# An encoder step with experts on one core: combination, norm and transposes taken in another order, and GpSimd adds in the last stage

## The chip, the core and the metric

The kernel runs on one core of one Trainium2 chip. The metric is device time in microseconds (us) of one execution. The kernel before has a median of 1436.46 us over three runs (1422.54, 1436.46 and 1446.48 us).

TensorE (PE) multiplies and transposes, VectorE (DVE) and ScalarE (ACT) do the elementwise work, GpSimd (POOL) issues gathers and some copies, SyncE (SP) issues most weight loads. Each engine has one program written out by hand and runs it strictly in order; they meet only on semaphores.

## The reference, cut to what matters

Two groups of tokens, a prompt of 512 and a sample of 32, go through two layers of width 1024. Layer 0 mixes by trailing means, layer 1 by attention over shared keys and values. Each layer ends in a mixture of 16 experts, of which each token uses two. What the change touches is the end of that mixture and, after layer 0, the projection behind it:

```python
y = sum over the token's two experts of combine[e] * (act_e @ w_down[e])
x = x + g2[:, None, :] * y                       # both layers end so
h = rms_norm(x, kv_norm) * (1 + scale) + shift   # only behind layer 0
proj = h @ w_kvf                                 # keys, values, forget logits
```

All of it is in float32.

## The kernel before, in words

The tokens are NT = 5 tiles: four of 128 prompt rows and one of the 32 sample rows (TS = 4). Experts write their rows to DRAM (`ys_d`); at the end of a layer GpSimd gathers them back, two rows per token, into `yg[:, t, 0, :]` and `yg[:, t, 1, :]` (L656 to L661, ten gathers, in the order of the tiles).

**Combination** (L1839 to L1851, inside `experts` of the vector program). ACT scales the first gathered row by its weight (L1325). DVE then does three instructions on 128 x 1024 elements: second row times its weight plus the first (L1843), times the gate (L1845), plus x (L1846), which counts `combined` up.

**Norm** of layer 0's result. ACT squares and sums a tile of x and takes the root (`square_root`, L1198 and L1200) behind a wait for `combined`. DVE takes the reciprocal, scales and shifts (`norm_tile`, L1557, L1558, L1561), which counts `h_ready` up. TensorE transposes the tile in two halves into banks pb[2] and pb[3] (`h_transposed`, L745), ACT copies the one (L1207), DVE the other (L1566).

The norm lags the combination by one tile on DVE in layer 0: with c for combination, n for norm and T for the copy of a transposed half, its order is c0 c1 n0 c2 T0 n1 c3 T1 n2 c4 T2 n3, and after the loop n4 T3 (L1863, L1864). ACT takes for each tile: scale, copy of the half of tile t-2, wait for `combined`, square and root of tile t-1.

**Projection.** `project(c)` (L1007) is one product of tile t with unit u of the weights (c = 5u + t): eight steps of the contraction, two instructions each, into pb[4 + c % 2]. The results are copied out by ACT where c is even and by DVE where it is odd (`copy_proj`). From c = 2 on, a product waits until the copy of product c-2 has freed its bank (L1019); products of unit 0 also wait for the copies of their own tile's transposes (L1015, L1016). TensorE's order is: transposes of tile 0, then for each t the transposes of tile t+1 and product t (L1022 to L1026). ACT's order behind the combination is: wait for all five combinations (L1340), root of tile TS (L1341), copy of tile 3's transposed half (L1342), then the copy of product 0 (L1386), of tile TS's half, of products 2 and 4.

At the end of layer 1 nothing follows the combination but the stores of x, one for each tile, which SP issues behind `combined` (L506 to L509); the last of them ends the kernel.

Of the kernel before, what the change touches and what calls it, by code (L numbers as in the profile page):

```python
# [12 lines left out]
def bass_yoco_stream_step(  # L13
# [7 lines left out]
    ALU, ACT, AX = mybir.AluOpType, mybir.ActivationFunctionType, mybir.AxisListType  # L21
# [72 lines left out]
    with ctx:  # L94
# [3 lines left out]
        def sem(name):  # L98
            return ctx.enter_context(nc.semaphore(name))
# [176 lines left out]
        yg_loaded = [sem(f"yg{i}_loaded") for i in range(NT)]  # L276
        combined = sem("combined")
        yg_scaled = sem("yg_scaled")
        out_stored = sem("out_stored")
        chain_v = sem("chain_v")  # L280
        chain_p = sem("chain_p")
# [234 lines left out]
        def _(pool):  # L516
# [91 lines left out]
            def dispatch(layer):  # L608
                b = layer * NE

                def load_x(v):

                    par = v % 2
                    g.indirect_dma_start(
                        out=xg[0:CAP[v], par, :], out_offset=None, in_=h_d[layer][:, :],
                        in_offset=bass.IndirectOffsetOnAxis(ap=idx[0:CAP[v], v:v + 1], axis=0)).then_inc(xg_loaded[par], 16)

                pool.wait_ge(idx_ready, layer + 1)
                pool.wait_ge(h_stored, 16 * NT * (layer + 1))
                load_x(0)  # L620
                load_x(1)
                if layer == 0:
                    load_ab(2)

                for v in range(NE):
                    if v + 2 < NE:
                        pool.wait_ge(E.tx, 2 * (b + v) + 2)
                        load_x(v + 2)
                    pool.wait_ge(E.ys_act, b + v + 1)
                    pool.wait_ge(E.ys_dve, b + v + 1)  # L630
                    if layer == 0 and v == 8:
                        for r0 in range(MAIN, YROWS, TP * P):
                            n = min(TP * P, YROWS - r0)
                            g.dma_start(ys_d[r0:r0 + n, :], x_prompt[0, 0:n, :]).then_inc(rows_filled, 16)
                    g.dma_start(ys_d[ROW0[v]:ROW0[v] + CAP[v], :], ysb[0:CAP[v], v % 2, :]).then_inc(y_stored[v % 2], 16)  # L635
                pool.wait_ge(pos_ready, layer + 1)
                n_ov = pool.value_load(tabi[0:1, NE + 2 * NOV:NE + 2 * NOV + 1], min_val=0, max_val=NOV)
                for par in range(2):
                    pool.wait_ge(y_stored[par], 16 * (NE // 2) * (layer + 1))
                pool.wait_ge(rows_filled, 16 * FILLS)  # L640
                with pool.If(n_ov > 0):
                    with pool.Fori(0, n_ov) as j:
                        row = pool.value_load(tabi[0:1, bass.ds(j + (NE + NOV), 1)], min_val=0, max_val=LEFT)
                        link_ov = g.tensor_copy(idxo[:, :], idx[:, bass.ds(j + NE, 1)])
                        link_ov.then_inc(ov_i[layer], 1)
                        pool.wait_ge(ov_i[layer], j + 1)
                        pool.sem_inc(passed_pool, 1)
                        g.indirect_dma_start(
                            out=xg[:, 0, :], out_offset=None, in_=h_d[layer][:, :],
                            in_offset=bass.IndirectOffsetOnAxis(ap=idxo[:, 0:1], axis=0)).then_inc(ov_x[layer], 16)  # L650
                        pool.wait_ge(ov_act[layer], 4 * j + 4)
                        pool.wait_ge(ov_dve[layer], 3 * j + 3)
                        g.dma_start(ys_d[bass.ds(row + MAIN, P), :], ysb[:, 0, :]).then_inc(ov_y[layer], 16)
                        pool.wait_ge(ov_y[layer], 16 * j + 16)

                for t in range(NT):  # L656
                    for r in range(2):
                        g.indirect_dma_start(
                            out=yg[0:rows[t], t, r, :], out_offset=None, in_=ys_d[:, :],
                            in_offset=bass.IndirectOffsetOnAxis(ap=posi[0:rows[t], r, t:t + 1], axis=0),  # L660
                        ).then_inc(yg_loaded[t], 16)  # L661

            dispatch(0)
            load_ab(3)
# [52 lines left out]
        def _(pe):  # L717
# [37 lines left out]
            def h_transposed(idx, stage_no, t):  # L755
                transposes(h, idx, lambda t: pe.wait_ge(h_ready, NORM_DONE[stage_no] - NT + t + 1), by_stride, [t])
# [234 lines left out]

            def tile_times_unit(bank, t, w):

                for k in range(KC):
                    if t < TP:
                        last = T.matmul(bank[:, :], hT[:, k, col[t]:col[t] + P], w[:, k * 512:(k + 1) * 512],  # L998
                                        start=(k == 0), stop=(k == KC - 1))
                        continue  # L1000
                    for j in range(4):
                        last = T.matmul(bank[32 * j:32 * j + DEC, 0:P], hT[:, k, SEQ:TOK],
                                        w[:, k * 512 + j * P:k * 512 + (j + 1) * P],
                                        start=(k == 0), stop=(k == KC - 1), tile_position=(0, 32 * j))
                return last

            def project(c):  # L1007

                u, t = divmod(c, NT)
                w = ring[:, u % 2, :]  # L1010
                if t == 0:
                    pe.wait_ge(slot_loaded[u % 2], 16 * (before_proj[u % 2] + u // 2 + 1))
                if u in (0, 4):
                    turn = (1 if u == 0 else 2) * NT + t + 1
                    pe.wait_ge(tr_act, turn)  # L1015
                    pe.wait_ge(tr_dve, turn)  # L1016
                if c >= 2:

                    pe.wait_ge((proj_act, proj_dve)[c % 2], c // 2)  # L1019
                tile_times_unit(pb[4 + c % 2], t, w).then_inc(proj_done, 1)  # L1020

            h_transposed(1, 2, 0)  # L1022
            for t in range(NT):
                if t + 1 < NT:
                    h_transposed(1, 2, t + 1)
                project(t)  # L1026
            narrow_product(2, (0, 1), 1, partT_f, f_done)
            for c in range(NT, 2 * NT):
                project(c)
# [131 lines left out]
        def _(act):  # L1161
# [33 lines left out]
            def square_root(n, t):  # L1195

                r = rows[t]
                A.activation(h[0:r, t, :], x[0:r, t, :], ACT.Square, accum_out=ssq[0:r, t:t + 1]).then_inc(squares, 1)  # L1198
                act.wait_ge(squares, NT * (n - 1) + t + 1)
                A.activation(rstd[0:r, t:t + 1], ssq[0:r, t:t + 1], ACT.Sqrt, scale=1.0 / D,  # L1200
                             bias=eps[0:r, :]).then_inc(root_ready, 1)
# [60 lines left out]
            def experts(layer):  # L1262
# [60 lines left out]
                for t in range(NT):  # L1323
                    act.wait_ge(yg_loaded[t], 32 * (layer + 1))
                    A.activation(yg[0:rows[t], t, 0, :], yg[0:rows[t], t, 0, :], ACT.Copy,  # L1325
                                 scale=wts[0:rows[t], 0, t:t + 1]).then_inc(yg_scaled, 1)
                    if layer == 0:
                        if t >= 2:
                            copy_transposed(1, hT, [t - 2])
                        if t:  # L1330
                            act.wait_ge(combined, t)
                            square_root(3, t - 1)

            route(0)
            store_ada(4)
# [3 lines left out]
            experts(0)  # L1339
            act.wait_ge(combined, NT)  # L1340
            square_root(3, TS)  # L1341
            copy_transposed(1, hT, [TP - 1])  # L1342

            def copy_proj(c, dst):

# [27 lines left out]
            def proj(*cs):  # L1373
                for c in cs:
                    copy_proj(c, (kk, vv, qq))
# [8 lines left out]
                copy_transposed(4, qT, tiles)  # L1384

            proj(0)  # L1386
            copy_transposed(1, hT, [TS])
            proj(2, 4)
            copy_partials(2, (0, 1), partT_f)

            act.wait_ge(f_abs, 1)
# [112 lines left out]
        def _(dve):  # L1504
# [277 lines left out]
            def experts(layer):  # L1782
# [53 lines left out]
                dve.wait_ge(g_loaded, (80, 144)[layer])  # L1836
                if layer == 0:
                    scale_ready(2)
                for t in range(NT):  # L1839
                    r, s = rows[t], t // TP  # L1840
                    dve.wait_ge(yg_scaled, NT * layer + t + 1)
                    y0, y1 = yg[0:r, t, 0, :], yg[0:r, t, 1, :]
                    link(V.scalar_tensor_tensor(out=y0, in0=y1, scalar=wts[0:r, 1, t:t + 1], in1=y0,  # L1843
                                                op0=ALU.mult, op1=ALU.add))
                    link(V.tensor_tensor(y0, y0, mod[0:r, 2, s, :], ALU.mult))  # L1845
                    V.tensor_tensor(x[0:r, t, :], x[0:r, t, :], y0, ALU.add).then_inc(combined, 1)  # L1846

                    if layer == 0 and t >= 2:
                        copy_transposed(1, hT, [t - 2])
                    if layer == 0 and t:  # L1850
                        norm_tile(2, 3, t - 1)  # L1851

            pick(0)
            places(0)
# [273 lines left out]
```

## Time and profile before

| | |
|---|---|
| three runs | 1422.54, 1436.46, 1446.48 us |
| the profiled execution | 1439.3 us, its span 1437.7 us |
| mean granted TensorE clock | 0.897 of full speed |
| busy share of the span | PE 81%, PEld 44%, DVE 32%, ACT 17%, POOL 10% |
| chain that ended last | PE 71%, DVE 14%, DMA 7%, issue 3% |
| combination, norm and product stage of layer 0 | about 545 to 640 us |
| combination at the end of layer 1 | 1416.67 to 1435.28 us |

Start times count from the start of the span. PE is TensorE's products, PEld its weight loads. An instruction's line can be that of a helper: L745 is every transpose of a 128-row tile by stride, L998 every step of a projection. A row of the timeline shows start, duration, engine, line, operation, the tiles written and read, and in brackets the idle time just before it with what ended it. The granted clock (PEclk) is 1.00 at 2.4 GHz and 0.50 at 1.2 GHz.

### The profile page before, as it was taken

The page shows a single profiled execution, that of the slowest core. Times are in us where ns is not written, and L with a number is a line of the kernel's source. Part 1 is how long each engine was busy: PE and PEld are TensorE (multiplying, and loading weights), DVE is VectorE, ACT ScalarE, POOL GpSimd, SP SyncE. Part 2 cuts the span into 40 slices and gives each one's busy share as a digit, 9 for nine tenths or more (in the row PEclk, how much of TensorE's full clock was granted, in tenths as well). Part 3 has the DMA queues.
Part 4 walks back from the last instruction along what each step waited for, and adds up shares of the span by engine and source line. Part 5 has one row for each costly group of instructions (what it writes and reads, how often), then busy time and mean ns, then how long its engine had stood idle before and what let it go on. Part 6 is the DMA issues. An engine that isn't in the chain of part 4 may idle for free.

```text
span 1437.7 us, 15209 instructions
## 1 busy us (share of the span) xinstructions
PE 1159.8 (81%) x5484; PEld 633.6 (44%) x5484; DVE 463.1 (32%) x1085; ACT 240.3 (17%) x541; POOL 137.5 (10%) x234
## 2 busy tenths in 40 slices
PE   2528857999989974999995888778962999999990
PEld 0016532444434432444554777655432444444440
DVE  3043662011100117264136667322357001111105
ACT  2002100111100114211122444221120001111101
POOL 4100001001010002000002000111000000110002
PEclk9768778999999996999997999878985999999995
DMA  9996769999999963312515000645141799999955
GB/s 362 404 394 253 299 249 343 409 413 414 409 397 410 413 240 123 111 59 62 184 59 158 6 0 0 199 114 201 59 183 34 270 365 385 413 406 407 403 186 194
DMA packets 69301, 359.00 MB, mean 250 GB/s; under 512 B 9693, under 2 KB 11181, under 8 KB 54346
## 3 DMA queue, kind: packets, MB, share of 16 engines
q1 hardware_dynamic: 44800, 285.79, 50.4%
q0 software_dynamic: 17920, 66.33, 13.8%
q10 hardware_dynamic: 6538, 6.31, 1.3%
q8 instruction: 27, 0.44, 0.1%
q14 instruction: 16, 0.13, 0.0%
HBM read 333.78 MB, written 28.56 MB: 252 GB/s over the span
## 4 chain that ended last, share of the span: by engine, by line
PE 71%; DVE 14%; DMA 7%; issue 3%; ACTq 2%; ACT 2%; POOL 1%; DVEq 0%; POOLq 0%; SPq 0%
PE pb L812 17%; PE pb L998 16%; PE pb L854 9%; PE pb L816 7%; PE pb L862 3%; PE pb L1092 2%; PE pb L806 2%; PE pb L745 2%; DMA gainb<-in_norm_g_dram 2%; DMA adab<-in_ada_b_dram 1%; DMA h<-h_d,idx 1%; DMA ada_d<-stage 1%; PE pb L1137 1%; DVE ring L2005 1%; PE pb L1069 1%
## 5 line engine op out<-in xcount | busy, mean ns | idle before, releaser
L812 PE MATMUL pb<-ring,h 128*128 128x512 f32 x576 | 259.5, 600 | 3.5 <-DVE h L1790 2.5
L998 PE MATMUL pb<-ring,hT_raw 128*128 128x512 f32 x512 | 225.4, 598 | 1.3 <-DVE hT_raw L1566 0.8
L812 PEld LDWEIGHTS pb<-ring,h 128*128 128x128 f32 x576 | 106.9, 192 | 125.2 <-issue 124.0
L998 PEld LDWEIGHTS pb<-ring,hT_raw 128*128 128x128 f32 x512 | 97.0, 192 | 116.7 <-issue 115.6
L1804 DVE COPY hT_raw<-pb 128x512 f32<-128x512 f32 (+1 forms) x32 | 22.1, 692 | 339.4 <-PE pb L854 203.2
L854 PE MATMUL pb<-ring,hT_raw 128*128 128x512 f32 x288 | 128.0, 597 | 0.0
L731 PE MATMUL pb<-ring,cT 128*32 128x512 f32 x448 | 67.0, 739 | 58.8 <-DMA ring<-in_ada_w_dram 25.0
L816 PE MATMUL pb<-ring,h 128*64 128x256 f32 x896 | 106.0, 384 | 0.0
L854 PEld LDWEIGHTS pb<-ring,hT_raw 128*128 128x128 f32 x288 | 53.6, 190 | 67.6 <-issue 67.6
L816 PEld LDWEIGHTS pb<-ring,h 128*64 128x64 f32 x896 | 60.6, 137 | 42.2 <-issue 14.5
L1799 DVE TENSOR_TENSOR h<-pb,h 128x512 f32<-128x512 f32 (+1 forms) x32 | 18.4, 575 | 157.5 <-PE pb L812 115.9
L635 POOL DMA_DIRECT2D ys_d<-hT_raw x32 | 18.2, 569 | 521.0 <-DVE hT_raw L1804 521.0
L1092 PE MATMUL pb<-ring 128*128 x320 | 47.9, 283 | 18.8 <-DVE ring L2020 18.8
L745 PE MATMUL pb<-ident,h 128*128 128x128 f32 (+1 forms) x160 | 28.0, 325 | 42.0 <-DVE h L1561 31.8
L1283 ACT ACTIVATE hT_raw<-pb 128x512 f32<-128x512 f32 (+1 forms) x32 | 16.1, 504 | 272.6 <-PE pb L843 272.6
L731 PEld LDWEIGHTS pb<-ring,cT 128*32 128x32 f32 x448 | 15.4, 126 | 103.0 <-DMA ring<-in_ada_w_dram 33.8
L1092 PEld LDWEIGHTS pb<-ring 128*128 128x128 f32 x320 | 42.3, 198 | 25.2 <-DVE ring L2020 22.5
L862 PE MATMUL pb<-ring,hT_raw 128*64 128x512 f32 x224 | 51.2, 598 | 1.0 <-issue 1.0
L1288 ACT ACTIVATE hT_raw<-pb 128x512 f32<-128x512 f32 (+1 forms) x32 | 19.0, 594 | 182.0 <-PE pb L854 94.1
L806 PEld LDWEIGHTS pb<-ident,h 128*128 128x128 f32 x256 | 33.5, 194 | 32.8 <-issue 26.1
L806 PE MATMUL pb<-ident,h 128*128 128x128 f32 x256 | 36.7, 289 | 13.3 <-DMA h<-h_d,idx 12.3
L745 PEld LDWEIGHTS pb<-ident,h 128*128 128x128 f32 (+1 forms) x160 | 23.5, 200 | 51.7 <-DVE h L1561 37.3
(322 smaller groups left out, 1309.5 us busy)
## 6 DMA issues: line engine op xcount, KB each, us to landing
ring<-in_w_gate_dram SPq DMA_DIRECT2D x32, 2048.0 KB, 11.9
ring<-in_w_up_dram SPq DMA_DIRECT2D x32, 2048.0 KB, 12.6
ring<-in_w_down_dram SPq DMA_DIRECT2D x32, 2048.0 KB, 13.7
ring<-in_ada_w_dram SPq DMA_DIRECT2D x24, 2048.0 KB, 10.4
ys_d<-hT_raw POOLq DMA_DIRECT2D x18, 512.0 KB, 8.0
ring<-in_kv_ada_w_dram SPq DMA_DIRECT2D x4, 2048.0 KB, 13.2
ring<-in_w_kvf_dram SPq DMA_DIRECT2D x4, 2048.0 KB, 8.9
mod<-ada_d POOLq DMA_DIRECT2D x14, 512.0 KB, 6.5
```

Of the source, the lines that this page charges most:

```text
L731: last = T.matmul(bank[32 * j:32 * j + 32, :], cT[:, 2 * u + k, :], w[:, k, j, :], start=(u == 0 and k == 0), stop=(u == 3 and k == 1), ti ...
L745: last = T.transpose(pb[2 + b][:, c * P:c * P + rows[t]], half_cols(src, t, 4 * b + c), ident[0:rows[t], 0:rows[t]])
L806: last = T.transpose(pb[half][:, c * P:(c + 1) * P], xg[:, par, 4 * half + c:D:KC], ident[:, :])
L812: return T.matmul(bank[:, :], xgT[:, par, k, :], w[:, k * DE:(k + 1) * DE], start=(k == 0), stop=(k == KC - 1))
L816: last = T.matmul(bank[HALF * a:HALF * a + HALF, 0:n], xgT[:, par, k, 0:HALF], w[:, k * DE + n * a:k * DE + n * a + n], start=(k == 0), st ...
L854: last = T.matmul(pb[5 + half][:, :], hactT[:, k, :], w[:, k * D + 512 * half:k * D + 512 * half + 512], start=(k == 0), stop=(k == KE - 1))
L862: last = T.matmul(pb[5][HALF * a:HALF * a + HALF, :], hactT_f[:, t0:t0 + HALF], w[:, k * D + 512 * a:k * D + 512 * a + 512], start=(k == 0 ...
L998: last = T.matmul(bank[:, :], hT[:, k, col[t]:col[t] + P], w[:, k * 512:(k + 1) * 512], start=(k == 0), stop=(k == KC - 1))
L1092: last = T.matmul(pb[6 + n % 2][:, 0:HD], PT[:, n % 2, c * P:(c + 1) * P], vv[:, c, bass.ds(j * 2 * HD + s * HD, HD)], start=(c == 0), sto ...
L1288: A.activation(ysb[0:m, par, 0:512], pb[5][0:m, :], ACT.Copy).then_inc(S.ys_act, 1)
L1799: V.tensor_tensor(hact[:, 0:n], pb[4][:, 0:n], sg[:, 0:n], ALU.mult).then_inc(S.hact, 1)
L1804: V.tensor_copy(ysb[0:P if big else HALF, par, 512:1024], src).then_inc(S.ys_dve, 1)
```

## The change

Four pieces. DVE's order in layer 0 becomes c0 n0 c1 T0 n1 c2 T1 n2 c3 T2 n3 c4, then as before n4 T3: each norm stands straight behind its own combination. TensorE transposes tile t+1 in the middle of product t, behind the fourth of its eight steps, instead of ahead of it. ACT copies product 0 ahead of tile 3's transposed half and product 2 ahead of tile TS's half. In layer 1, for tiles 2 to 4, ACT also scales the second gathered row, GpSimd adds the two, and DVE is left with the gate and the addition to x.

```diff
+        yg_summed = sem("yg_summed")
...
+                if layer == 1:
+                    for t in range(2, NT):
+                        pool.wait_ge(yg_scaled, NT + 2 + 2 * (t - 1))
+                        g.tensor_tensor(out=yg[0:rows[t], t, 0, :], in0=yg[0:rows[t], t, 0, :],
+                                        in1=yg[0:rows[t], t, 1, :], op=ALU.add).then_inc(yg_summed, 1)
...
-            def tile_times_unit(bank, t, w):
+            def tile_times_unit(bank, t, w, midway=None):
                 for k in range(KC):
+                    if midway is not None and k == KC // 2:
+                        midway()
...
-            def project(c):
+            def project(c, midway=None):
...
-                tile_times_unit(pb[4 + c % 2], t, w).then_inc(proj_done, 1)
+                tile_times_unit(pb[4 + c % 2], t, w, midway).then_inc(proj_done, 1)
             h_transposed(1, 2, 0)
             for t in range(NT):
-                if t + 1 < NT:
-                    h_transposed(1, 2, t + 1)
-                project(t)
+                project(t, (lambda: h_transposed(1, 2, t + 1)) if t + 1 < NT else None)
...
+                    elif t >= 2:
+                        A.activation(yg[0:rows[t], t, 1, :], yg[0:rows[t], t, 1, :], ACT.Copy,
+                                     scale=wts[0:rows[t], 1, t:t + 1]).then_inc(yg_scaled, 1)
...
             square_root(3, TS)
-            copy_transposed(1, hT, [TP - 1])
...
             proj(0)
+            copy_transposed(1, hT, [TP - 1])
+            proj(2)
             copy_transposed(1, hT, [TS])
-            proj(2, 4)
+            proj(4)
...
-                for t in range(NT):
+                def combine(t):
...
+                    if layer == 0 or t < 2:
+                        dve.wait_ge(yg_scaled, NT * layer + t + 1)
+                        link(V.scalar_tensor_tensor(out=y0, in0=y1, scalar=wts[0:r, 1, t:t + 1], in1=y0,
+                                                    op0=ALU.mult, op1=ALU.add))
+                    else:
+                        dve.wait_ge(yg_summed, t - 1)
                     link(V.tensor_tensor(y0, y0, mod[0:r, 2, s, :], ALU.mult))
                     V.tensor_tensor(x[0:r, t, :], x[0:r, t, :], y0, ALU.add).then_inc(combined, 1)
-                    if layer == 0 and t >= 2:
-                        copy_transposed(1, hT, [t - 2])
-                    if layer == 0 and t:
-                        norm_tile(2, 3, t - 1)
+                if layer == 1:
+                    for t in range(NT):
+                        combine(t)
+                    return
+                combine(0)
+                norm_tile(2, 3, 0)
+                combine(1)
+                for t in range(2, NT):
+                    copy_transposed(1, hT, [t - 2])
+                    norm_tile(2, 3, t - 1)
+                    combine(t)
```

## Rows read from the trace of the kernel before

**Rows 1.** The page's chain of waits, shares of the span by engine.

```profile
PE 71%; DVE 14%; DMA 7%; issue 3%; ACTq 2%; ACT 2%; POOL 1%; DVEq 0%; POOLq 0%; SPq 0%
```

**Rows 2.** Timeline of layer 0's combinations and norms: start, duration, engine, line.

```profile
545.26 1.28 DVE L1843 SCALAR_TENSOR_TENSOR ring<-ring,wts 128x1024 f32<-128x1024 f32 x1 [9.49 <-ACT ring L1325]
547.84 1.23 DVE L1846 TENSOR_TENSOR x<-x,ring 128x1024 f32<-128x1024 f32 x1
549.10 1.06 ACT L1198 ACTIVATE h<-x 128x1024 f32<-128x1024 f32 x1 [0.86 <-DVE x L1846]
550.26 1.28 ACT L1200 ACT_TABLE_LOAD   x1
551.56 0.29 ACT L1200 ACTIVATE rstd<-ssq,eps 128x1 f32<-128x1 f32 x1
552.70 0.15 DVE L1557 RECIPROCAL rstd<-rstd 128x1 f32<-128x1 f32 x1
554.21 1.23 DVE L1561 TENSOR_TENSOR h<-h,mod 128x1024 f32<-128x1024 f32 x1
555.35 1.28 DVE L1843 SCALAR_TENSOR_TENSOR ring<-ring,wts 128x1024 f32<-128x1024 f32 x1
...
559.18 0.69 DVE L1566 COPY hT_raw<-pb 128x512 f32<-128x512 f32 x1
...
562.43 1.28 DVE L1843 SCALAR_TENSOR_TENSOR ring<-ring,wts 128x1024 f32<-128x1024 f32 x1
578.78 1.21 DVE L1561 TENSOR_TENSOR h<-h,mod 32x1024 f32<-32x1024 f32 x1
```

**Rows 3.** The same timeline: TensorE's transposes and products, ACT's two copies.

```profile
562.57 1.97 PE L745 MATMUL pb<-ident,h 128*128 128x128 f32 x8 [5.11 <-DVE h L1561]
579.60 1.04 PE L745 MATMUL pb<-ident,h 128*128 128x128 f32 x8
580.24 0.60 ACT L1207 ACTIVATE hT_raw<-pb 128x512 f32<-128x512 f32 x1 [4.42 <-PE pb L745]
580.73 0.59 ACT L1349 ACTIVATE ring<-pb 128x512 f32<-128x512 f32 x1
581.47 7.10 PE L998 MATMUL pb<-ring,hT_raw 128*128 128x512 f32 x16 [0.82 <-DVE hT_raw L1566]
596.56 1.95 PE L1002 MATMUL pb<-ring,hT_raw 128*32 128x128 f32 x64
```

**Rows 4.** Stretches: length, busy time of PE, PEld, DVE, ACT, POOL, granted clock, DMA.

```profile
571.85:579.60 7.75, 7.75 (x25) 3.92 (x24) 6.80 (x11) 3.26 (x7) 0.00 (x0) 1.00 0.00 0
...
425.64:433.13 7.49, 0.00 (x1) 0.01 (x1) 0.69 (x1) 1.07 (x2) 1.53 (x2) 0.73 0.92 322
433.13:436.00 2.87, 2.87 (x10) 2.35 (x11) 0.42 (x1) 0.39 (x1) 0.00 (x0) 0.51 1.05 444
```

**Rows 5.** Timeline: a product of 16 instructions that began on the slow clock.

```profile
1113.67 9.55 PE L812 MATMUL pb<-ring,h 128*128 128x512 f32 x16 [2.46 <-DVE h L1790]
```

**Rows 6.** Timeline of the end of layer 1.

```profile
1421.29 1.15 ACT L1325 ACTIVATE ring<-ring,wts 128x1024 f32<-128x1024 f32 x1 [1.62 <-DMA ring<-ys_d,posi]
1422.96 1.23 DVE L1846 TENSOR_TENSOR x<-x,ring 128x1024 f32<-128x1024 f32 x1
1424.41 1.15 ACT L1325 ACTIVATE ring<-ring,wts 128x1024 f32<-128x1024 f32 x1 [1.96 <-DMA ring<-ys_d,posi]
1434.07 1.21 DVE L1846 TENSOR_TENSOR x<-x,ring 32x1024 f32<-32x1024 f32 x1
```

**Rows 7.** One line's instructions, shortest, median and longest in ns.

```profile
L2010 DVE SCALAR_TENSOR_TENSOR bands<-bands x64: 218/220/669, 782.5 to 904.1; 128x1 f32<-128x1 f32 x64
```

**Rows 8.** Timeline of the attention stage: a GpSimd copy and DVE beside it.

```profile
785.92 0.67 DVE L2010 SCALAR_TENSOR_TENSOR bands<-bands 128x1 f32<-128x1 f32 x1
785.97 0.62 POOL L700 COPY gainb<-ring 128x512 f32 x1 [3.71 <-DVE bands L2005]
787.33 0.22 DVE L2010 SCALAR_TENSOR_TENSOR bands<-bands 128x1 f32<-128x1 f32 x1
```

More of the change, by code:

```diff
@@ L1838, in experts @@
                     scale_ready(2)
-                for t in range(NT):
+                def combine(t):
                     r, s = rows[t], t // TP
-                    dve.wait_ge(yg_scaled, NT * layer + t + 1)
                     y0, y1 = yg[0:r, t, 0, :], yg[0:r, t, 1, :]
-                    link(V.scalar_tensor_tensor(out=y0, in0=y1, scalar=wts[0:r, 1, t:t + 1], in1=y0,
-                                                op0=ALU.mult, op1=ALU.add))
+                    if layer == 0 or t < 2:
[4 more added lines that the diff above has]
+                        dve.wait_ge(yg_summed, t - 1)
                     link(V.tensor_tensor(y0, y0, mod[0:r, 2, s, :], ALU.mult))
                     V.tensor_tensor(x[0:r, t, :], x[0:r, t, :], y0, ALU.add).then_inc(combined, 1)
-                    if layer == 0 and t >= 2:
-                        copy_transposed(1, hT, [t - 2])
-                    if layer == 0 and t:
-                        norm_tile(2, 3, t - 1)
+                if layer == 1:
[9 more added lines that the diff above has]
+                    combine(t)
             pick(0)
```

## The prediction

> **What bounds the kernel now.** I read the page's chain of waits first: TensorE holds 71% of it, DVE 14% [rows 1]. The change sits in two of the places where DVE holds it, so next I read two timelines.
>
> In layer 0 DVE works without a pause from the first combination at 545.26 on [rows 2]. The first norm ends at 554.21 + 1.23 = 555.44, and tile 0's transposes follow [rows 2]. Tile 1's transposes stand ahead of product 0 and wait 5.11 us for tile 1's norm until 562.57, so product 0 starts only behind them, at about 564.5 (562.57 + 1.97) [rows 3]. From there TensorE hardly stops: product 2 starts at 581.47 and the sample tile's product at 596.56. The 0.82 us wait ahead of product 2 carries DVE's name, but by the code it is ACT's copy of product 0, which stands behind the copy of tile 3's half: 580.73 + 0.59 = 581.32 [rows 3].
>
> At the end of layer 1 DVE is the chain: from tile 1's end at 1422.96 + 1.23 = 1424.19 it goes to 1434.07 + 1.21 = 1435.28 [rows 6]. Only the last store follows.
>
> **DVE's new order in layer 0.** Nothing is added to DVE, but the lag goes that hid ACT's root. A combination takes 549.07 - 545.26 = 3.81. Then ACT squares and sums (549.10 to 550.26, 1.16) and takes the root (0.29); with handovers of 0.03 and 0.04 that is 1.52 from combination to reciprocal. From the reciprocal it is 552.70 to 555.35, 2.65, until DVE can start the next combination, and 2.74 until the norm's end [rows 2]. The copy of a transposed half (0.69) fits into the 1.52. So a tile's turn is 3.81 + 1.52 + 2.65 = 7.98, against 562.43 - 555.35 = 7.08 before [rows 2].
>
> Tile 0 pays more: before its first root ACT loads a table (1.28), under combination 1 so far. Now DVE waits for it: reciprocal at 551.56 + 0.29 + 0.04 = 551.89, norm 0 at 554.63 (0.8 earlier than before), combination 1 from 554.54, then 562.5, 570.5 and 578.5. Norms 1 to 3 end at 562.6, 570.6 and 578.6, combination 4 at 582.3, norm 4 at 582.3 + 1.52 + 2.74 = 586.6 (before: 578.78 + 1.21 = 579.99 [rows 2]).
>
> **TensorE and ACT in layer 0.** Product 0 no longer waits for norm 1. It starts when DVE has copied tile 0's half, behind combination 1 (554.54 + 3.81 = 558.35, + 0.69): about 559.15, 5.4 us earlier. It starts on the slow clock, as such a product did elsewhere: 9.55 [rows 5]. At full clock it is 7.10 [rows 3]. With tile 1's transposes amid it (1.0, from the 1.04 [rows 3]) it ends at 569.7, product 1 with tile 2's at 577.7. Norms 1 and 2 are in time; DVE copies tile 1's half at 566.4, after the transposes.
>
> Product 2 then needs its bank, so ACT's copy of product 0. The change puts that copy ahead of tile 3's half, but not ahead of the two lines before: the wait for all five combinations and the sample tile's root. With combination 4 at 582.3 and 1.49 for handover, square and root, ACT copies from 583.8 to 584.4, and product 2 starts at 584.6 (0.15 behind the copy, as 581.32 to 581.47 [rows 3]). That is 3.1 later than 581.47, behind a pause of about 7 us.
>
> Behind it three things differ from before. Tile 3's transposes now fall inside product 2 (+1.0). The pause costs clock: after an empty stretch of 7.49 the granted clock was 0.51 for the next 2.87 [rows 4]; the price of such a restart lies between 1.0 (transposes of 1.97 for 1.04 [rows 3]) and 2.45 (9.55 for 7.10 [rows 3, 5]). I take 2.0, nearer to the product, since a product is what runs here. Tile 3's halves are copied by 591.8 and DVE's copy of product 1, now behind norm 4 and tile 3's half, by 592.6, under product 2's second half, so product 3 does not wait. Sum: 3.1 + 1.0 + 2.0 = **+6.1 us** at the sample tile's product, 4.1 to 6.6 by the clock's ends (nothing for it at the least), and 0.8 more if slow transposes make DVE wait for tile 1's half.
>
> Later work moves along: SP's next weight load (behind the fifth product) and GpSimd's loads for the next norm (behind norm 4) shift by as much as their users, and from here to the attention TensorE follows product on product, with nothing to give back.
>
> **Layer 1.** ACT's three extra scalings cost 1.15 each, under DVE's work: tile 2's second row is ready at 1421.29 + 2.3 = 1423.6, tile 3's at 1426.7, tile 4's at 1429.0 [rows 6]. DVE drops 3 x 1.24, GpSimd gains three additions that the trace nowhere shows. Nothing else is queued on GpSimd; SP's stores wait for DVE alone. The nearest row is GpSimd's copy of 512 elements, 0.62 [rows 8]: 1.23 for 1024 is the lower end, and 2.46, both inputs read one after the other, the upper. I take 2.4, as an addition reads twice what the copy reads.
>
> Would they run beside DVE? The trace says no. DVE's one-column instruction with two operands in SBUF takes 0.22; beside a GpSimd copy it took 0.67 (785.92 to 786.59) and ended with the copy (785.97 + 0.62) [rows 8]. It runs 64 times, longest 669 ns [rows 7]. All of DVE's instructions in the combination read two SBUF tiles. If each excludes GpSimd's addition, the rest is a sum: from 1424.19, 3 x 2.4 + 6 x 1.23 = 14.6 gives 1438.8, **+3.5 us**. With 1.23 for an addition it is +0.0, with 2.46 +3.7.
>
> The Trainium skill, "SBUF — State Buffer", section "Who interferes with whom", states that a DVE instruction with two SBUF inputs and a GpSimd one that reads SBUF shut each other out for the whole instruction; the rows above agree for a copy, no row shows an addition. By the skill's "GPSIMD Engine Reference", section "Performance versus the Vector engine", 2048 elements take 4497 ns, so an estimate of 2.25 for an addition here; by it layer 1 would come to +3.0. It speaks against giving GpSimd two-input work at all.
>
> **Sum.** 6.1 + 3.5 = +9.6 us. On the profiled execution (1439.3, span 1437.7) that is 1448.9; that execution stands 2.8 above the median, so on the median of 1436.46 it is **1446 us**.
>
> **Rivals.**
> *The early start is kept.* If ACT frees bank 4 before product 1 ends at 577.7, TensorE never pauses: product 2 with transposes ends at about 585.7, product 3 and the sample's transposes bring the sample tile's product to 593.9, 2.7 before 596.56. With +3.5 that is +0.8, 1437, no slower. For it: the 5.4 us are real. Against: ACT's copy would have to start by 577.0, so combination 4 to end by 575.5, and my DVE chain ends it at 582.3. Chance 0.1.
> *GpSimd adds beside DVE.* Then each tile costs DVE 2.46 and follows its sum: with 2.4 an addition, sums at 1426.0, 1429.1 and 1431.5, end at 1434.0, -1.3; with 1.23, -2.4. Total +4.8, 1441. Against it the 0.67. Chance 0.14.
> *The delay is absorbed,* by a wait behind the projections that no longer costs. Then layer 1 alone remains, +3.5: 1440. Against: 71% of the chain is TensorE [rows 1]. Chance 0.13.
> *TensorE stays slow.* If transposes amid the products keep the granted clock at 0.5 until product 3 is done, each of the four products takes about twice its 7.10 instead: +28 in place of the 2.0 for the restart and of what product 0's own slow start costs inside the pause, 1472, slower. It decides from where the clock does not rise after product 0. Against: eight transposes and most of a product in one stretch were granted 1.00 [rows 4]. Chance 0.03.
>
> **How the numbers follow.** The forecast has 0.6; by itself it spans +4.1 to +11.1 (0.8 for tile 1's half, 3.7 for the adds), 1441 to 1448. The rivals reach down to 1437. The runs of before lie from 14 below to 10 above their median, which counts for more than any of these: a median of such runs can be off by some 8 either way. So 1431 to 1456. A difference of 2%, 29 us, is about what a measurement of this kernel can tell from no change; and only the last rival comes near it. Faster 0.01, same 0.95, slower 0.04 (the last rival, and the forecast's upper end with an unlucky set of runs).
>
> **What would show it.** Right: DVE idle before each reciprocal of layer 0, 2.8 us the first time and 0.8 later; TensorE's product 0 at about 559, a pause of some 7 us ahead of product 2 that ends with ACT's copy, and a granted clock of 0.5 behind it; in layer 1 DVE's instructions drawn out to the ends of GpSimd's additions. Wrong: no pause ahead of product 2, GpSimd's additions of under 1.3, or DVE's instructions at 1.23 beside them.

## The result and the profile after

The kernel after the change took 1448.87 us in the median of six runs (1442.06 to 1455.05), the kernel before beside it 1438.39 (1422.54 to 1446.48): +10.5 us. The profiled execution took 1447.47 us, its span 1445.9 against 1437.7, +8.2. The ratio of that comparison is 1.0131, interval 1.0088 to 1.0174, about twice the 0.7% that was forecast. The ratio compares, for each kernel, only the runs within 1.5% of its own fastest, which leaves out the two longest of before's six (1446.38 and 1446.48) and none of after's, so that 1448.87 is set against 1430.19 instead of 1438.39: 18.7 us, of which 8.2 come from those two. A second comparison of the same two kernels, below, gives 1.0006 (0.9960 to 1.0051). The two intervals do not meet, so at least one of them measures something besides the change. What makes runs of one kernel differ so much, the experiments had to show.

**Layer 0.** Timeline of the kernel after, DVE and ACT: start, duration, engine, line. L1855 is the combination's first instruction (L1843 before), L1567 the reciprocal, L1357 ACT's copy of a product (L1349 before), L1204 and L1206 square and root. Behind them stands the one wait of this kind in the kernel before, ahead of tile 3's reciprocal.

```profile
544.32 1.28 DVE L1855 SCALAR_TENSOR_TENSOR ring<-ring,wts 128x1024 f32<-128x1024 f32 x1 [9.69 <-ACT ring L1331]
549.32 1.28 ACT L1206 ACT_TABLE_LOAD   x1
550.94 0.16 DVE L1567 RECIPROCAL rstd<-rstd 128x1 f32<-128x1 f32 x1 [2.82 <-ACT rstd L1206]
558.94 0.16 DVE L1567 RECIPROCAL rstd<-rstd 128x1 f32<-128x1 f32 x1 [0.82 <-ACT rstd L1206]
566.94 0.16 DVE L1567 RECIPROCAL rstd<-rstd 128x1 f32<-128x1 f32 x1 [0.94 <-ACT rstd L1206]
574.94 0.16 DVE L1567 RECIPROCAL rstd<-rstd 128x1 f32<-128x1 f32 x1 [0.94 <-ACT rstd L1206]
580.15 1.21 DVE L1860 TENSOR_TENSOR x<-x,ring 32x1024 f32<-32x1024 f32 x1
581.40 1.05 ACT L1204 ACTIVATE h<-x 32x1024 f32<-32x1024 f32 x1 [6.49 <-DVE x L1860]
582.78 0.57 ACT L1357 ACTIVATE ring<-pb 128x512 f32<-128x512 f32 x1
```

```profile
574.48 0.17 DVE L1557 RECIPROCAL rstd<-rstd 128x1 f32<-128x1 f32 x1 [0.71 <-ACT rstd L1200]
```

DVE, which waited for ACT's root once before (0.71), now waits for it ahead of every reciprocal, 2.82 the first time, when the table is loaded, then under 1 for tiles 1 to 3 and 1.39 for the sample tile. The reciprocals of the first four tiles stand exactly 8.00 apart. The last combination ends at 581.36, ACT squares and takes the root, and only then (582.78) copies product 0. TensorE shows the rest. The same timeline, TensorE's rows (L751 transposes, L1006 products, L1010 the sample tile's product):

```profile
558.27 5.33 PE L1006 MATMUL pb<-ring,hT_raw 128*128 128x512 f32 x8 [2.56 <-DVE hT_raw L1576]
563.44 1.04 PE L751 MATMUL pb<-ident,h 128*128 128x128 f32 x8
564.32 7.03 PE L1006 MATMUL pb<-ring,hT_raw 128*128 128x512 f32 x16
571.18 1.04 PE L751 MATMUL pb<-ident,h 128*128 128x128 f32 x8
572.07 3.60 PE L1006 MATMUL pb<-ring,hT_raw 128*128 128x512 f32 x8
583.50 6.37 PE L1006 MATMUL pb<-ring,hT_raw 128*128 128x512 f32 x8 [7.83 <-ACT ring L1357]
589.70 1.05 PE L751 MATMUL pb<-ident,h 128*128 128x128 f32 x8
590.59 7.03 PE L1006 MATMUL pb<-ring,hT_raw 128*128 128x512 f32 x16
602.17 1.95 PE L1010 MATMUL pb<-ring,hT_raw 128*32 128x128 f32 x64
```

Product 0 starts 13.95 behind the first combination. TensorE then works through products 0 and 1 with the transposes amid them, and stops for 7.83 in front of product 2; the row names ACT's copy. What the pause costs beside its length stands in the granted clock (stretches of the kernel after: length, busy time of PE, PEld, DVE, ACT, POOL, clock, DMA):

```profile
575.67:583.50 7.83, 0.01 (x1) 0.04 (x1) 6.23 (x9) 1.92 (x4) 0.00 (x0) 0.69 0.00 0
583.50:587.50 4.00, 4.00 (x5) 1.82 (x6) 2.08 (x2) 0.00 (x0) 1.59 (x3) 0.50 0.02 5
591.00:602.00 11.00, 11.00 (x32) 5.05 (x30) 1.37 (x3) 0.88 (x2) 0.00 (x0) 1.00 0.29 86
```

The granted clock was 0.50 behind the pause, and product 2's first half took 6.37 where product 1's second half took 3.60. From first combination to the sample tile's product it is 57.85 us, against 51.30 before [rows 2, 3]. Of the 6.55 between them, 2.97 is product 2's later start (39.18 behind the first combination, for 36.21), 0.89 the transposes inside it (589.70 to 590.59), and the rest, 2.69, the restart.

**End of layer 1.** Timeline of the kernel after (L666 GpSimd's addition, L1859 and L1860 what is left to DVE of tiles 2 to 4):

```profile
1428.56 1.23 DVE L1860 TENSOR_TENSOR x<-x,ring 128x1024 f32<-128x1024 f32 x1
1429.08 2.91 POOL L666 TENSOR_TENSOR ring<-ring 128x1024 f32<-128x1024 f32 x1 [2.28 <-ACT ring L1340]
1432.02 3.37 DVE L1859 TENSOR_TENSOR ring<-ring,mod 128x1024 f32<-128x1024 f32 x1 [2.24 <-POOL ring L666]
1434.27 3.31 POOL L666 TENSOR_TENSOR ring<-ring 32x1024 f32<-32x1024 f32 x1
1435.42 3.25 DVE L1860 TENSOR_TENSOR x<-x,ring 128x1024 f32<-128x1024 f32 x1
1438.59 1.21 DVE L1859 TENSOR_TENSOR ring<-ring,mod 128x1024 f32<-128x1024 f32 x1
1442.22 1.21 DVE L1860 TENSOR_TENSOR x<-x,ring 32x1024 f32<-32x1024 f32 x1
```

All three additions, shortest, median and longest in ns:

```profile
L666 POOL TENSOR_TENSOR ring<-ring x3: 2340/2912/3309, 1429.1 to 1434.3; 128x1024 f32<-128x1024 f32 x2, 32x1024 f32<-32x1024 f32 x1
```

The two engines take turns. DVE's instruction of 1432.02 lasts 3.37 where DVE's instructions of this size lasted 1.23 before [rows 6]: GpSimd's second addition, which starts at 1431.96, runs until 1434.30 (it lasts 2.34, the shortest of the three). GpSimd's third starts at 1434.27 and ends only at 1437.58, 2.19 behind the end of that DVE instruction at 1435.39. DVE's next one starts at 1435.42 and ends 1.09 behind GpSimd, at 1438.67. The stage, from the first combination (1422.27) to the last addition's end (1443.43), takes 21.16, against 18.61 before.

The whole difference of the two profiles is then told: -0.94 at the first combination of layer 0 (544.32 for 545.26), +6.55, -0.01 between the sample tile's product and layer 1's first combination (820.10 for 820.11), +2.55, together +8.15 of the 8.2.

### The profile page after: what moved, and what is told of

The parts are those of the page before. It is cut to its first block, busy times and chain, and to the rows that moved or that the text cites. A ratio compares the mean times of both kernels' runs of the same rounds, so it can differ in the third digit from the quotient of the medians.

```text
span 1445.9 us, 15212 instructions
## 1 busy us (share of the span) xinstructions
PE 1162.2 (80%) x5484; PEld 630.0 (44%) x5484; DVE 463.8 (32%) x1082; ACT 243.8 (17%) x544; POOL 145.7 (10%) x237
## 4 chain that ended last, share of the span: by engine, by line
PE 70%; DVE 14%; DMA 7%; issue 3%; ACT 2%; ACTq 2%; POOL 1%; DVEq 0%; POOLq 0%
PE pb L818 17%; PE pb L1006 15%; PE pb L860 9%; PE pb L822 7%; PE pb L868 3%; PE pb L1098 2%; PE pb L812 2%; PE pb L751 2%; DMA adab<-in_ada_b_dram 2%; DMA gainb<-in_norm_g_dram 2%; DMA ada_d<-stage 1%; DMA h<-h_d,idx 1%; DVE h L1568 1%; PE pb L1075 1%; PE pb L1143 1%
## 5 line engine op out<-in xcount | busy, mean ns | idle before, releaser
L1006 PE MATMUL pb<-ring,hT_raw 128*128 128x512 f32 x512 | 229.7, 606 | 10.8 <-ACT ring L1357 7.8
L1006 PEld LDWEIGHTS pb<-ring,hT_raw 128*128 128x128 f32 x512 | 98.0, 195 | 128.9 <-issue 128.7
L860 PE MATMUL pb<-ring,hT_raw 128*128 128x512 f32 x288 | 128.0, 597 | 0.0
L737 PE MATMUL pb<-ring,cT 128*32 128x512 f32 x448 | 70.0, 766 | 56.9 <-DMA ring<-in_ada_w_dram 24.8
L1098 PE MATMUL pb<-ring 128*128 x320 | 47.6, 281 | 18.7 <-DVE ring L2041 18.7
L751 PE MATMUL pb<-ident,h 128*128 128x128 f32 (+1 forms) x160 | 27.1, 318 | 36.2 <-DVE h L1571 26.1
L812 PEld LDWEIGHTS pb<-ident,h 128*128 128x128 f32 x256 | 33.6, 194 | 32.8 <-issue 25.9
L1453 ACT ACTIVATE ring<-ring,bands 128x128 f32<-128x128 f32 (+1 forms) x64 | 35.9, 562 | 60.2 <-DVE bands L2031 60.2
```

The lines of the kernel that those rows point to most:

```text
L737: last = T.matmul(bank[32 * j:32 * j + 32, :], cT[:, 2 * u + k, :], w[:, k, j, :], start=(u == 0 and k == 0), stop=(u == 3 and k == 1), ti ...
L751: last = T.transpose(pb[2 + b][:, c * P:c * P + rows[t]], half_cols(src, t, 4 * b + c), ident[0:rows[t], 0:rows[t]])
L812: last = T.transpose(pb[half][:, c * P:(c + 1) * P], xg[:, par, 4 * half + c:D:KC], ident[:, :])
L860: last = T.matmul(pb[5 + half][:, :], hactT[:, k, :], w[:, k * D + 512 * half:k * D + 512 * half + 512], start=(k == 0), stop=(k == KE - 1))
L1098: last = T.matmul(pb[6 + n % 2][:, 0:HD], PT[:, n % 2, c * P:(c + 1) * P], vv[:, c, bass.ds(j * 2 * HD + s * HD, HD)], start=(c == 0), sto ...
L1453: A.activation(S_sb[:, n % 4, 0:w], S_sb[:, n % 4, 0:w], ACT.Exp, bias=mx[:, n, 2:3], accum_out=rs[:, n, 0:1]).then_inc(at_exp, 1)
```

## The experiments

Theory: the change costs what these two stages show, and nothing else. Rivals: the delay of layer 0 is absorbed; GpSimd adds beside DVE; or, after the first ratio, another 9 us lie where one pair of profiles does not show them. From each profile four times are read off the same way as above. Of copy_early, dead_adds, dead_fills, before_b and before_c there is one run each, the profiled one, so of them only the profile is read:

| kernel | first expert starts | first combination to sample tile's product | end of layer 1 | span |
|---|---|---|---|---|
| before | 233.75 | 51.30 | 18.61 | 1437.7 |
| after | 232.36 | 57.85 | 21.16 | 1445.9 |
| whole_again | 233.15 | 57.76 | 21.22 | 1446.1 |
| layer0_only | 219.30 | 57.95 | 18.61 | 1433.5 |
| layer1_only | 223.32 | 51.74 | 21.18 | 1429.2 |
| old_dve_order | 218.99 | 49.54 | 18.84 | 1423.1 |
| copy_early | 227.82 | 50.86 | 21.20 | 1433.1 |
| dead_adds | 218.42 | 51.49 | 24.78 | 1427.9 |
| dead_fills | 227.98 | 52.10 | 18.62 | 1431.1 |
| all_early | 237.02 | 46.30 | 18.62 | 1437.3 |
| before_b | 217.09 | 51.47 | 18.62 | 1421.7 |
| before_c | 234.17 | 51.60 | 18.62 | 1440.8 |
| held_loads | 223.04 | 51.69 | 18.63 | 1424.7 |
| all_early_held | 224.00 | 46.73 | 18.62 | 1428.3 |

The stretch between the two stages, from the sample tile's product to layer 1's first combination, is not in the table. It takes 820.09 to 820.14 in before's three profiles, 820.10 in after, and 816.88 to 824.38 over all fourteen.

**The same pair again.** No edit.

> The whole change once more, five rounds beside the kernel before. The profiles of the two kernels differ by 8.2 us of span: +6.55 in layer 0's stage, +2.55 at the end of layer 1, -0.94 ahead of both. Theory (the two stages are all there is): 0.5 to 0.8% slower, +8 to +11 us. Rival (another 9 us lie somewhere that one pair of profiles does not show): 1.1 to 1.6% slower, as the first comparison's 1.0131.

Median 1445.29 of 12 runs against 1436.89 of 35: +8.4 us, 0.6%, as the theory had it. The ratio is 1.0006 (0.9960 to 1.0051), which neither expected. The change's twelve runs fall into a low group (four, 1428.06 to 1431.92) and a high one (eight, 1442.14 to 1453.87), and a middle value of a few such runs jumps by 10 us with the side of the gap that it falls on. The stages repeat within 0.1 us.

**Layer 0's part alone.** The edit is against the change; the comments are added here, and longer lines are cut with dots.

```diff
-                if layer == 1:                      # GpSimd's additions
-                    for t in range(2, NT): ...
...
-                    elif t >= 2:                    # ACT's second scaling
-                        A.activation(yg[0:rows[t], t, 1, :], ...)
...
-                    if layer == 0 or t < 2:         # DVE
+                    if True:
...
-                    else:
-                        dve.wait_ge(yg_summed, t - 1)
```

> The change without its part in layer 1 (DVE does all three instructions of every tile there, GpSimd and ACT add nothing). Theory (ACT's late copy of product 0): from the first combination to the sample tile's product 57.9 us in layer 0, as in the whole change, against 51.3 before; end of layer 1 as before (18.6 us); +6.5 us in all. Rival (the delay of layer 0 is absorbed later): within 2 us of before.

57.95 and 18.61: the delay is that of the whole change, and nothing absorbs it up to the attention. The last long product of the projections on the chain of waits starts 156.86 behind the sample tile's product, here (744.98) as in the kernel before (753.42). Behind it this profile is longer, not shorter: its stretch to layer 1 is the 824.38, 4.3 more than in the change, which has the same code there. Median 1441.64 against 1436.89, +4.8; ratio 1.0035 (0.9996 to 1.0075).

**Layer 1's part alone**, on the kernel before: the lines of the change for GpSimd, ACT and DVE there.

> The kernel before with the change's part in layer 1 alone: ACT scales the second row, GpSimd adds for tiles 2 to 4. Theory (GpSimd's additions and DVE's instructions exclude each other): the end of layer 1 takes 21.2 us instead of 18.6, +2.5 us in all. Rival (they run beside each other): 17.3 us, -1.3.

51.74 and 21.18: +2.6 in its stage, as the theory had it, and not -1.3. In the runs' time it doesn't show: median 1436.51 against 1436.89, ratio 1.0001 (0.9963 to 1.0039, which holds +2.6 us too).

**DVE's old order** under the rest of layer 0's part.

```diff
-                combine(0)
-                norm_tile(2, 3, 0)
-                combine(1)
-                for t in range(2, NT):
-                    copy_transposed(1, hT, [t - 2])
-                    norm_tile(2, 3, t - 1)
-                    combine(t)
+                for t in range(NT):
+                    combine(t)
+                    if t >= 2:
+                        copy_transposed(1, hT, [t - 2])
+                    if t:
+                        norm_tile(2, 3, t - 1)
```

> Layer 0 of the change with DVE's order put back alone (c0 c1 n0 c2 T0 n1 ...): TensorE's transposes stay amid the products, ACT's copies stay in the new order; layer 1 as before. Theory (norms straight behind their combinations make combination 4 late, and so ACT's copy of product 0): combination 4 ends 27.9 us behind the first one's start, ACT copies product 0 at about 31 us, before product 1 ends, TensorE does not pause, and the sample tile's product starts 48 to 48.5 us behind the first combination, against 51.3 before and 57.9 in the change: -3 us in all. Rival (transposes amid the products are the cost): 55 us or more, with the pause still there.

49.54, 1.8 less than before and 8.3 less than the change. Timeline of this kernel (L1000 products, L1348 ACT's copy of a product):

```profile
544.84 6.63 PE L1000 MATMUL pb<-ring,hT_raw 128*128 128x512 f32 x8 [2.56 <-DVE hT_raw L1567]
559.95 7.37 PE L1000 MATMUL pb<-ring,hT_raw 128*128 128x512 f32 x16
562.93 0.57 ACT L1348 ACTIVATE ring<-pb 128x512 f32<-128x512 f32 x1
```

ACT's copy runs at 562.93, 32.8 behind the first combination, 1.8 later than expected and 5.6 earlier than in the change. The pause is gone but for about 0.3: the row that holds product 1's second half and product 2's first takes 7.37 where such rows take 7.03. So the transposes amid the products and ACT's new order are a gain, and DVE's order, with ACT's copy where the change has it, turns it into a loss. It missed the 48 to 48.5 by 1.0 to 1.5; product 0's first half, on the slow clock, took 6.63 here and 5.33 in the change. Median 1434.52 against 1436.89, ratio 0.9961 (0.9924 to 0.9998).

**ACT's copy of product 0 first**, in the whole change.

```diff
+            copy_proj(0, (kk, vv, qq))
             act.wait_ge(combined, NT)
             square_root(3, TS)
...
-            proj(0)
             copy_transposed(1, hT, [TP - 1])
```

> The whole change, with ACT's copy of product 0 moved ahead of the wait for all five combinations and of the sample tile's root; nothing else. Times count from the first combination's start. Theory (this copy's place makes the pause): the copy runs at about 31.2 us instead of 38.5, product 2 starts at 31.5 instead of 39.2 and on the fast clock; then product 3 waits about 3 us for DVE's copies of tile 3's half and of product 1, which stand behind the last norm, and the sample tile's product starts at 51 us (57.9 in the change, 51.3 before). Rival (the pause comes from something else): product 2 still at 39, sample tile's product at 57 to 58. End of layer 1 as in the change, 21.2 us.

50.86, as forecast. Timeline of this kernel (L1354 ACT's copy of a product, L1892 DVE's):

```profile
566.31 7.24 PE L1006 MATMUL pb<-ring,hT_raw 128*128 128x512 f32 x16
569.16 0.58 ACT L1354 ACTIVATE ring<-pb 128x512 f32<-128x512 f32 x1
573.39 1.05 PE L751 MATMUL pb<-ident,h 128*128 128x128 f32 x8
580.48 0.67 DVE L1892 COPY ring<-pb 128x512 f32<-128x512 f32 x1
581.29 3.67 PE L1006 MATMUL pb<-ring,hT_raw 128*128 128x512 f32 x8 [3.42 <-DVE ring L1892]
```

The copy runs at 569.16, 30.5 behind the first combination at 538.66, and TensorE goes from product 1 into product 2 with a pause of 0.2 at most (7.24 for 7.03). The wait that takes its place is the one expected: 3.42 ahead of product 3, for DVE's copy of product 1, behind the last norm. Behind this pause the granted clock is 1.00 and product 3's half takes 3.67.

**Additions and fills that nobody waits for**, on the kernel before, beside DVE's combinations at the end of layer 1.

```diff
+                if layer == 1:
+                    pool.wait_ge(yg_scaled, NT + 2)
+                    for t in range(2, NT):
+                        link(g.tensor_tensor(out=xg[:, 0, :], in0=xg[:, 0, :], in1=xg[:, 1, :], op=ALU.add))
```

> The kernel before; at the end of layer 1 GpSimd adds two tiles of data that nobody reads, three times, beside DVE's combinations, and nobody waits for it. Theory (an addition on GpSimd and a DVE instruction with two SBUF operands exclude each other): each addition holds up DVE by 2.2 to 2.4 us, the end of layer 1 takes 25 to 26 us instead of 18.6, and single DVE instructions last 3.3 us or more. Rival (only the new waits cost): 18.6 us, DVE's instructions at 1.2 to 1.3.

For the fills the last line is `link(g.memset(hf[:, 0:2048], 0.0))`.

> As the dead additions, but GpSimd fills a dead tile of 2048 elements three times: it writes SBUF and reads nothing. Theory in its narrow form (it is GpSimd's reading that excludes DVE): the end of layer 1 stays at 18.6 to 18.8 us. Its wide form (any GpSimd instruction excludes DVE): about 1.8 us for each fill, some 24 us.

The stage takes 24.78 with the additions and 18.62 with the fills. DVE's gate (L1849), shortest, median and longest in ns, in the kernel with additions and then in the one with fills, there with the fills themselves:

```profile
L1849 DVE TENSOR_TENSOR ring<-ring,mod x10: 1211/1224/3250, 530.9 to 1423.0; 128x1024 f32<-128x1024 f32 x8, 32x1024 f32<-32x1024 f32 x2
```

```profile
L1849 DVE TENSOR_TENSOR ring<-ring,mod x10: 1211/1224/1226, 542.1 to 1426.2; 128x1024 f32<-128x1024 f32 x8, 32x1024 f32<-32x1024 f32 x2
L665 POOL MEMSET h<- x3: 1804/1804/1818, 1414.6 to 1418.3; 128x2048 f32 x3
```

Three additions cost DVE 6.17, 2.06 each, though nothing depends on them; three fills of 1.80 cost it nothing. Both write SBUF and only the additions read it, so it is GpSimd's reading that excludes DVE. The Trainium skill, "SBUF — State Buffer", section "Who interferes with whom", says that a DVE instruction with two SBUF inputs contends with a GpSimd instruction that reads SBUF and not with one that only writes it; both halves agree with the 24.78 and the 18.62 here. The 24.78 is just below the 25 to 26 that was expected.

**All copies early:** layer 0's part with four lines moved and a dummy root. The lines are shown in their new places only.

```diff
+                if layer == 0:                      # ACT, ahead of the first gathered row
+                    A.activation(rs[:, 0, 1:2], eps[:, :], ACT.Sqrt)
...
+            copy_proj(0, (kk, vv, qq))              # ACT
+            copy_transposed(1, hT, [TP - 1])
             act.wait_ge(combined, NT)
             square_root(3, TS)
...
+            copy_transposed(1, hT, [TP - 1])        # DVE
+            copy_proj(1)
             norm_tile(2, 3, TS)
```

> A version meant to beat both: layer 0 of the change, with ACT's copies of product 0 and of tile 3's half ahead of the wait for all combinations, DVE's copies of tile 3's half and of product 1 ahead of the last norm (in the time in which it waits for the root), and ACT's table for the root loaded by a dummy root before the first gathered row arrives; layer 1 as before. Theory: no pause of TensorE behind product 0, DVE waits 1.5 instead of 2.8 us for the first root, the sample tile's product starts 46 to 47 us behind the first combination (51.3 before, 57.9 in the change): -4.5 to -5 us in all. Rival (DVE's chain of norms still sets the end): 50 us or more.

46.30: 5.0 less than before and 11.5 less than the change, with the change's order of norms. In the runs it doesn't show: median 1435.52 against 1435.35, ratio 0.9986 (0.9951 to 1.0021, which holds -5 us too). Its profile began layer 0's experts at 237.02, later than any other.

**Where the spread lies.** The kernel before, twice more.

> The kernel before, unchanged, once more under a profile. The ten profiles so far, of eight kernels, start layer 0's first expert anywhere from 218.4 to 237.0 us, with no relation to what was changed behind it, while first combination to sample tile's product (51.3 to 52.1 where layer 0 is unchanged) and the end of layer 1 (18.6 where it is unchanged) repeat within 1 us. Theory (the spread of whole runs lies ahead of the experts): this profile's span minus its first expert's start is 1204 us within 5, whatever the span. Rival (it lies in the changed stages or behind): the start is near 233.8 and the rest differs.

> The same once more, for a third draw of the kernel before: span minus first expert's start 1204 us within 5 by the theory.

Three draws of one kernel: first expert at 217.09, 233.75 and 234.17, spans 1421.7, 1437.7 and 1440.8. Span less start is 1204.6, 1204.0 and 1206.6. So in these profiles the kernel's spread of 19 us lies ahead of its first expert, but for some 2.5. The chain of waits in order of time, start and duration, of before_b and then before_c, has the place:

```profile
22.41 22.69 DMA adab<-in_ada_b_dram
46.40 10.65 DMA ada_d<-stage
59.98 18.45 DMA gainb<-in_norm_g_dram
```

```profile
24.94 20.20 DMA adab<-in_ada_b_dram
46.44 20.95 DMA ada_d<-stage
70.31 23.41 DMA gainb<-in_norm_g_dram
```

Three small transfers in a row, biases, store of the first modulation rows, reload and gain: 51.8 us in the one, 64.6 in the other, which is 12.8 of the 17.1 between their first experts. Meanwhile the weight loads fill the DMA engines (DMA share 1.02 to 1.04 from 20 to 78 us, in both). The twelve profiles in which the loads are not held fall into two groups here: in five the last of the three transfers ends at 77 to 82 us and the first expert starts at 217 to 223, in seven it ends at 92 to 95 and the first expert starts at 228 to 237. What decides between them, no run shows.

**Holding the weight loads**, on the kernel before and on all copies early.

```diff
             for n in range(2, NADA):
+                if n == 4:
+                    sp.wait_ge(ab_loaded, 80)
```

> The kernel before with one wait more: SP issues the fifth of its 28 modulation weight loads only when the five small loads of the first norm's shift, scale and gain have landed. Theory (three small transfers in a row, the biases, the store of the first modulation rows and their reload, 62 us in before's chain and 49 in the shortest, queue behind the weight loads, and this queueing is the spread): the three take 25 us or less together, the first norm starts by 60 us instead of 94.7, and layer 0's first expert at 200 to 215 us instead of 218 to 237; 10 to 25 us faster in all. Rival (the weight loads themselves set the end of that stage): holding them costs their time, the first expert starts no earlier than 230, and the kernel is up to 15 us slower.

> The all-early version of layer 0 with the same hold of the weight loads. Theory: the gains add, as they lie in different stages: 5 us from layer 0 (sample tile's product 46 to 47 us behind the first combination) and what the hold gives, 15 to 30 us faster than before, 1 to 2%. Rival: only the 5 us remain, or less.

The same view of held_loads:

```profile
38.02 1.68 DMA ada_d<-stage
42.63 6.95 DMA gainb<-in_norm_g_dram
50.01 12.02 DMA ring<-in_ada_w_dram
```

The store falls to 1.68 and the reload with the gain to 6.95, so the length of these two did come from the weight loads. The first norm starts at 80, not by 60: the weight loads come next on the chain, and the first expert starts at 223.04, neither by 215 nor after 230. So each side had a part, and neither its numbers. Median 1427.40 of 10 runs (1424.42 to 1434.07) against 1434.86 of 23 (1419.62 to 1446.70): -7.5 us where 10 to 25 were expected, ratio 0.9959 (0.9924 to 0.9995), and the spread falls from 27 us to 10. With all copies early the median is 1424.21 of 12 runs (1417.20 to 1430.75), -10.7 us, ratio 0.9951 (0.9910 to 0.9991): the lowest median of all versions here, though less of a gain than the 15 to 30 that were expected.

## Why the prediction was right and wrong

| step | forecast | measured in the kernel after |
|---|---|---|
| DVE's first wait for the root, then the others | 2.8, then 0.8 | 2.82, then 0.82 to 0.94 |
| a tile's turn on DVE | 7.98 | 8.00 |
| product 0 behind the first combination | 13.9 | 13.95 |
| ACT's copy of product 0 behind it | 38.5 | 38.46 |
| pause ahead of product 2 | about 7 | 7.83 |
| product 2's later start | 3.1 | 2.97 |
| transposes inside product 2 | 1.0 | 0.89 |
| restart on the slow clock | 2.0 (1.0 to 2.45) | 2.69 |
| layer 0 | +6.1 | +6.55 |
| one addition on GpSimd | 2.4 | 2.19 to 2.34 |
| end of layer 1 | +3.5 | +2.55 |
| both stages | +9.6 | +9.1 |

The mechanisms held, each by an experiment that takes it away or repeats it alone: the late copy (copy_early, old_dve_order), the exclusion (dead_adds, dead_fills), the delay that nothing absorbs (layer0_only). All four rivals fall: the early start is not kept, though copy_early, old_dve_order and all_early show that it can be; GpSimd does not add beside DVE; the delay is not given back; and the clock was at 1.00 again before product 2 was done. One reading was wrong without weight in the sum: DVE did not work without a pause before, it waited 0.71 for tile 3's root.

Two terms of the sum were mis-sized. The restart, put at 2.0, measured 2.69, above the upper end of 2.45: the product elsewhere that gave that end [rows 5] is one draw and not a bound. First halves that began on the slow clock took 5.24 (copy_early), 5.33 and 6.37 (after) and 6.63 (old_dve_order), for 3.60 at full clock. And layer 1, put at +3.5, measured +2.55: the sum took full additions and full DVE instructions, but an instruction that had been waiting ended sooner behind the other engine's than a full one takes (the first and third addition 2.20 and 2.19, the second, which hardly waited, 2.34; DVE's 1.09 for 1.23). The Trainium skill's 4497 ns for 2048 elements, "GPSIMD Engine Reference", "Performance versus the Vector engine", halved to an estimate of 2.25, was nearer than my 2.4, and the +3.0 that the prediction works out with it was nearer too. One error is +0.45 for layer 0, the other -0.95 for layer 1; that the sum of +9.6 came out within 0.5 of the measured +9.1 is in part luck.

The step that failed is the last one, from the sum to the runs: "The runs of before lie from 14 below to 10 above their median, which counts for more than any of these", and "A difference of 2%, 29 us, is about what a measurement of this kernel can tell from no change". I took the spread as noise without a place, put some 8 us on either side for it, and gave 0.95 to "same", as if a difference under 2% could not be told from none. Under 2% it stayed, but the first comparison did tell it from none: 1.0131 with an interval of 0.43% to either side, twice the 0.7% that the sum makes. The change did not cost twice the sum: the two stages take +9.1, the medians of all runs differ by +10.5 and +8.4, and the means of all 18 runs of the change and the 41 of before beside them by +8.3. What doubled the ratio is which of before's few runs it was compared with, 8.2 us as worked out above.

I never asked the profile where runs of one kernel differ. It has an answer, in rows that I did not read: 62 us of before's chain (20.80, 19.27 and 22.37) are three small transfers under full DMA engines, ahead of anything the change touches. Profiles of one kernel differ by 17 us ahead of the first expert, nearly twice what the change costs, while its two stages repeat within 0.3. That the runs without a profile differ for the same reason is argued, not shown, as they carry no trace; that holding the loads brings the spread of the runs from 27 us to 10 speaks for it.

## What to carry to other kernels

Work that is put straight behind its producer loses the lag that hid another engine's part of it; before moving it, add up what that other engine does in between, and look for what stands behind the last such step in a fixed order (here a copy that frees a bank). Work is not taken off DVE by giving GpSimd instructions that read SBUF while DVE's have two operands there: the two add up. When an effect is half a per cent, compare the stages of several profiles that hold it, and find first where runs of the same kernel part.

## What was not expected of the hardware

Three small transfers, behind 2 MB loads that filled the DMA engines, took 49 to 68 us in a row over twelve profiles, 52 to 65 in the three of one kernel; with the loads held, the store among them took 1.68 instead of 10.65 to 20.95. GpSimd's fill of 2048 elements took 1.80 beside DVE and cost it nothing. Behind a pause of TensorE of 3.42 (copy_early) the granted clock was at 1.00, behind one of 7.83 at 0.50 for at least 4.00. The length of the pause alone does not decide it: in the kernel after, product 0 ran on the slow clock (5.33 for a half) behind a pause of only 2.56, where TensorE had done no more than eight transposes, slow themselves (1.97), since an idle stretch of 22.79.
